# 32 unread products on TensorE in five waits of a two-layer hybrid decoder

## The chip, the cores and the metric

The kernel runs on one core of a Trainium2 chip. The metric is the device time of one execution in microseconds (us), as the median of several runs. "Before" is the kernel without the change.

## What is computed

One inference step of a decoder of two layers, on 256 prompt tokens and 8 x 4 sample tokens (288 in all), model width 1024, all in float32. Cut to its skeleton:

```python
# layer 0: attention over keys that an indexer selects, then a dense SwiGLU
q, k, v, qi, ki, wi = project(rms_norm(x)); q, k = rms_norm(q), rms_norm(k)
idx = top_k(sum_h w * relu(qi . ki))                 # 64 keys (prompt), 256 (samples)
x = x + softmax(q . k[idx]) v[idx] @ w_o
x = x + (silu(xn @ w_gate) * (xn @ w_up)) @ w_down
# layer 1: S5 state space with a GLU, then top-2-of-8 SwiGLU experts
x = x + glu(gelu(s5(xn @ w_in)) @ w_glu)
logits = xn @ w_router + b                            # (288, 8)
top_v, top_i = top_k(logits, 2); gates = softmax(top_v)
out = sum_e combine[:, e] * swiglu_e(xn)              # 8 experts, D_FF 2816
```

The samples attend to 1024 cached keys each, which lie in pages that a table names.

## The kernel before, in words

Activations lie transposed: model dimension on the 128 partitions in 8 chunks (`x`, `xn` are 128 x 8 x 288), tokens along the free axis. Weights stream through a ring of 6 slots in chunks of 128 x 1024. For most products each weight chunk and each activation is split into a high and a low part of a reduced float32 type: ScalarE casts the high part (L1247 for the layers' chunks, L1577 and L1625 for the experts'), VectorE subtracts the low part (L1708, L2232, L2307), and TensorE does three products for one (L650, L651, L652; in the experts L1145 to L1147 and L1170 to L1172). Plain float32 products, such as the q projection (L638) and all small ones, are one call each, and the profile shows each call as two records.

Every engine has its own instruction list, written out by hand in the order that it is to run, with counting semaphores between the lists. So TensorE runs its list strictly in that order, and a product put ahead of a `wait_ge` delays whatever comes after the wait if it isn't done when the wait ends. The places of TensorE's list that the change touches are these:

- `q_sums` (L773 to L787), after the q projection. Sixteen float32 products with 2 moving columns sum the squares of the prompt's queries (L779). Then TensorE waits for `q_sqb`, the squares of the samples' queries, which GpSimd makes (L2501). Then 16 small products (L785) finish the sums. ScalarE takes the root (L1347), VectorE the scales (L1899, L1900), and VectorE forms the samples' queries (L1916). TensorE goes on with the masked logits of two prompt groups (`p_logits`, L810 and L813), the logits of the first pair of samples (`s_logits`, L845 and L851), the transposes of the two prompt groups' probabilities (L822), their values (L832) and the transposes of the samples' probabilities (`s_turn`, L861). Between these stand, on VectorE in this order, the maxima of the two prompt groups (L1925, L1927), two rounds of the prompt's top-k (L1798, L1799), the two normalisations (L1934, L1936), and the samples' maximum (L1949, L1950). ScalarE does the exponentials (L1375, L1391) and the copies (L1383).
- After the last attention step (`s_back(3)`, L882) TensorE waits for `so` and `po`, and in the output projection's first chunk for the low part of the attention's output (L2037). The projection is 8 chunks of 24 products (L650 to L652).
- Between router and experts: three transposes of the logits (L1092); a wait for VectorE's top-2 choice (`route`, L2251); 8 small float32 products that count the tokens ahead of each in its expert's list (L1099, L1100, L1102); a wait for VectorE's selection matrix of expert 0 (L2265); three small products (`rows_of(0)`, L1115) that give the token numbers; then a wait of several us in which VectorE forms the indices (L2314, L2318), GpSimd gathers the tokens from device memory with an indirect DMA (L2622), and VectorE scales them (L2328); eight transposes (`gathered_turn`, L1124, four calls each half); a wait for the split of the gathered tokens (L1603, L2287).
- The experts: 8 experts of 11 pairs of units. A pair is `gate_up` (24 products of 512 columns), transposes of the hidden values (L1156) and `down` (12 products). `gate_up` of pair s+1 stands ahead of `down` of pair s.

Of the kernel before, what the change touches and what calls it, by code (L numbers as in the profile page):

```python
# [24 lines left out]
T = TP + NS  # L25
# [145 lines left out]
def build(nc, dr):  # L171
# [27 lines left out]
    ps = nc.alloc_psum_tensor("ps", [P, 8, 512], F32)  # L199

    def v(off, *dims):
        n = math.prod(dims)
        a = arena[:, off:off + n]
        if len(dims) == 1:
            return a
        names = "abcdef"[:len(dims)]
        return a.rearrange(f"p ({' '.join(names)}) -> p {' '.join(names)}", **dict(zip(names, dims)))
# [9 lines left out]
    def const(name):  # L217
        o, n = CONST[name]
        return arena[:, A_CONST + o:A_CONST + o + n]
# [9 lines left out]
    ident, pairsum, iota, before = (const(x) for x in ("ident", "pair", "iota", "before"))  # L229
# [8 lines left out]
    x, xn, rstd = v(A_X, KD, T), v(A_XN, KD, T), v(A_RS, T)  # L238
# [126 lines left out]
    def ringc(n, part):  # L365

        return ring[:, n % RING, part * CH:(part + 1) * CH].rearrange("p (k m) -> p k m", k=KD)
# [250 lines left out]
    def _(pe):  # L618
        mm = nc.tensor.matmul
# [4 lines left out]
        def norm_sum(i, k):  # L624
# [5 lines left out]
            elif k == KD - 1:  # L630
                m.then_inc(S["ss"], 1)

        def project(out, chunk, i=None):

            for k in range(KD):
                if i is not None:
                    pe.wait_ge(S["xn"], KD * i + k + 1)
                m = mm(out, chunk[:, k, :], xn[:, k, :], start=(k == 0), stop=(k == KD - 1))  # L638
            return m
# [107 lines left out]
        for bp in range(4):  # L747
            pe.wait_ge(S["relu"], bp + 1)
            for k in range(4):
                m = mm(ps[32 * k:32 * k + 32, 4, 0:SEG], wsel_t[:, bp, :], relu_s[:, bp, k * SEG:(k + 1) * SEG],  # L750
                       start=(bp == 0), stop=(bp == 3))
# [5 lines left out]
        first, rest = ringc(4, 0), ring[:, 3, :].rearrange("p (w k m) -> p w k m", w=3, k=KD)  # L757
        for i, (t0, nt) in enumerate(BLK):
            for k in range(KD):
                w = xn[:, k, t0:t0 + nt]  # L760
                if i < 2:
                    mm(ps[:, 5 + i, 0:128], w, first[:, k, :], start=(k == 0), stop=(k == KD - 1))
                    m = mm(ps[:, 5 + i, 128:512].rearrange("p (a b) -> p a b", a=3), w, rest[:, :, k, :],
                           start=False, stop=(k == KD - 1), skip_group_check=True)
                else:
                    for j in range(4):
                        m = mm(ps[32 * j:32 * j + 32, 7, 0:128], w, first[:, k, :] if j == 0 else rest[:, j - 1, k, :],
                               start=(k == 0), stop=(k == KD - 1))
# [4 lines left out]
        def q_sums():  # L773

            pe.wait_ge(S["q_sq"], 8)
            for c in range(8):
                for qk in range(2):
                    o = 448 + 16 * (c // 4) + 8 * qk + 2 * (c % 4)
                    mm(ps[:, 2, o:o + 2], sqq[:, c, qk * 128:(qk + 1) * 128], pairsum[:, 0:128:64], start=True, stop=True)  # L779
            pe.wait_ge(S["q_sqb"], 1)  # L780
            for bp in range(4):
                for b2 in range(2):
                    for p in range(2):
                        o = slice(64 * b2 + 32 * p, 64 * b2 + 32 * p + 32)
                        m = mm(ps[o, 2, 480 + bp:481 + bp], sqb[:, 2 * bp + b2, p].rearrange("q r g t -> q (r g t)"),  # L785
                               ones[:, 0:1], start=True, stop=True)
            m.then_inc(S["q_ss"], 1)  # L787
# [38 lines left out]
        def p_values(i):  # L826
            p, gh, qk = groups[i]
            pe.wait_ge(S["pt_c"], i + 1)
            for kb in range(qk + 1):
                for r in range(2):  # L830
                    n = 2 * p + r
                    m = mm(ps[64 * r:64 * r + 64, p_bank(i), 0:256], vn[:, kb, n * 64:(n + 1) * 64],  # L832
                           p_probt(i)[:, kb, r * 256:(r + 1) * 256], start=(kb == 0), stop=(kb == qk))
            m.then_inc(S["po_mm"], 1)
# [44 lines left out]
        def s_back(bp):  # L879

            pe.wait_ge(S["so_c"], bp + 1)
            nc.tensor.transpose(ps[:, 7, 384:512], out_s, ident).then_inc(S["so_t"], 1)  # L882
# [44 lines left out]
        s_values(3)  # L927
        p_values(7)
        s_back(3)

        pe.wait_ge(S["so"], 4)
        pe.wait_ge(S["po"], 8)
# [158 lines left out]
        for i in range(3):  # L1091
            m = nc.tensor.transpose(ps[:, 6, 64 * i:64 * i + 64], logit_rows[0:64, i * 128:(i + 1) * 128], ident[0:64, 0:64])  # L1092
        m.then_inc(S["xt_mm"], 1)

        pe.wait_ge(S["route"], 1)
        selm = v(M_RT + 24, 3, 8)
# [4 lines left out]
        for i, (t0, nt) in enumerate(BLK):  # L1101
            m = mm(ps[:, 7, 32:40], ones[0:nt, :], selm[0:nt, i, :], start=(i == 0), stop=(i == 2))  # L1102
        m.then_inc(S["xt_mm"], 1)

        def experts(ne, at, ids, first=False):

            units = ne * NF

            def rows_of(e):

                pe.wait_ge(S["mS"], at(1, e + 1))
                if e:
                    pe.wait_ge(S["xg_lo"], at(2, 2 * e))
                for i, (t0, nt) in enumerate(BLK):
                    m = mm(ps[:, 6, 0:4], onehot[0:nt, i, :], ids[0:nt, i, e, :], start=(i == 0), stop=(i == 2))  # L1115
                m.then_inc(S["mi_mm"], 1)

            def gathered_turn(e, hf):

                pe.wait_ge(S["xsc"], at(2, 2 * e + hf + 1))  # L1120
                if e:
                    pe.wait_ge(S["xg_lo"], at(2, 2 * (e - 1) + hf + 1))
                for k in range(4):
                    m = nc.tensor.transpose(ps[:, 6 + hf, k * 128:k * 128 + CAP],  # L1124
                                            xgn[:, (4 * hf + k) * 128:(4 * hf + k + 1) * 128], ident)
                m.then_inc(S["mg_mm"], 1)

            def gate_up(p):

                e, j = p // NPR, p % NPR  # L1130
                for f in (2 * p, 2 * p + 1):
                    if first and f < AHEAD:
                        pe.wait_ge(S["first_lo"], f + 1)
                    else:
                        pe.wait_ge(S["chunk_lo"], at(NF, C_MOE + f + 1))
                if j == 0:
                    pe.wait_ge(S["xg_lo"], at(2, 2 * e + 2))
                before_ = [i for i in range(p) if GU_BANK[i % NPR] == GU_BANK[j]]
                if before_:
                    pe.wait_ge(S["mh"], at(NPR, before_[-1] + 1))  # L1140
                hi, lo = wg_pair(p), pair_lo(p)
                o = ps[:, GU_BANK[j], :].rearrange("p (u c) -> p u c", u=2)
                for k in range(KD):
                    c = slice(k * 256, (k + 1) * 256)
                    mm(o, xg_hi[:, e % 2, k, :], hi[:, :, c], start=(k == 0), stop=False)  # L1145
                    mm(o, xg_hi[:, e % 2, k, :], lo[:, :, c], start=False, stop=False)  # L1146
                    m = mm(o, xg_lo[:, e % 2, k, :], hi[:, :, c], start=False, stop=(k == KD - 1))  # L1147
                m.then_inc(S["mgu"], 1)

            def turn(p):  # L1150

                pe.wait_ge(S["mh"], at(NPR, p + 1))
                if p:
                    pe.wait_ge(S["mt_lo"], at(NPR, p))
                for u2 in range(2):
                    m = nc.tensor.transpose(ps[:, 5, u2 * CAP:(u2 + 1) * CAP], he[:, u2, :], ident)  # L1156
                m.then_inc(S["mt_mm"], 1)

            def down(f):

                e, j = f // NF, f % NF
                pe.wait_ge(S["mt_lo"], at(NPR, f // 2 + 1))
                pe.wait_ge(S["d_lo"], at(NF, f + 1))
                if j == 0 and e:
                    pe.wait_ge(S["my"], at(2, 2 * e))
                lo = moe_slot_lo(SLOT[f % MSLOTS])[:, 2 * CH:3 * CH]
                for hf in range(2):
                    c = slice(hf * 512, (hf + 1) * 512)
                    o = ps[:, 3 + hf, :]
                    mm(o, ht_hi[:, f % 2, :], wd_of(f, units)[:, c], start=(j == 0), stop=False)  # L1170
                    mm(o, ht_hi[:, f % 2, :], lo[:, c], start=False, stop=False)  # L1171
                    m = mm(o, ht_lo[:, f % 2, :], wd_of(f, units)[:, c], start=False, stop=(j == NF - 1))  # L1172
                m.then_inc(S["used"], 1)

            rows_of(0)
            for hf in range(2):
                gathered_turn(0, hf)
            pairs = units // 2
            for s in range(pairs + 1):
                e, j = s // NPR, s % NPR  # L1180
                if s:
                    turn(s - 1)
                if s < pairs:
                    gate_up(s)
                if s:
                    down(2 * s - 2)
                    down(2 * s - 1)
                if s >= pairs:
                    continue
                if e + 1 < ne and j == J_INDEX:  # L1190
                    rows_of(e + 1)
                if e + 1 < ne and j in (J_GATHER, J_GATHER + 1):
                    gathered_turn(e + 1, j - J_GATHER)
# [1609 lines left out]
```

## Time and profile before

| | |
|---|---|
| median of 3 runs | 1417.11 us (1415.43 to 1418.02) |
| the profiled execution's own time | 1420.93 us |
| its span | 1419.3 us, 23256 instructions |
| TensorE busy | 1343.0 us, 95% of the span, mean granted clock 0.973 |
| VectorE, ScalarE, GpSimd busy | 1118.2, 848.6, 371.4 us |
| the chain that ended last | PE 88%, DVE 5%, ACT 3%, issue 2%, DMA 1% |

PE is TensorE's products, PEld its weight loads, DVE VectorE, ACT ScalarE, POOL GpSimd, SP the queue that issues most DMAs. The granted clock is a share of TensorE's full 2.4 GHz; it takes only the two levels 1.0 (2.4 GHz) and 0.5 (1.2 GHz), so that a stretch with a mean between the two holds one change. The share of busy time says little of a single stage. The experts are more than half of the span and nearly all TensorE; the change is ahead of them.

### The profile page before, as it was taken

How to read it: one execution, taken by the hardware profiler on the slowest of the kernel's cores; microseconds unless marked ns; L12 is line 12 of the kernel's file. 1: busy time of each engine (PE TensorE's matmuls, PEld its weight loads, DVE VectorE, ACT ScalarE, POOL GpSimd, SP SyncE). 2: the span in 40 equal slices, each digit the busy share in tenths (PEclk: the TensorE clock that was granted, in tenths of full speed). 3: DMA queues.
4: the chain of work that ended last, by engine and by line, in shares of the span. 5: the costliest groups of instructions: out<-in, count | busy, mean ns of one | idle time of the engine just before them, and what ended most of it. 6: DMA issues, size and time to landing. Idle time of an engine off the chain costs nothing.

```text
span 1419.3 us, 23256 instructions
## 1 busy us (share of the span) xinstructions
PE 1343.0 (95%) x8541; PEld 1125.8 (79%) x8541; DVE 1118.2 (79%) x1431; ACT 848.6 (60%) x1124; POOL 371.4 (26%) x476
## 2 busy tenths in 40 slices
PE   7898999899998998969999999999999999999996
PEld 6675588899998888957888888888888888888884
DVE  5697656866755896548988998989889989989883
ACT  5524644334444554446777777777777777777773
POOL 3444515899986010000002020020020200200000
PEclk9997999999999899969999999999999999999998
DMA  7574754355666541647999999999999999999981
GB/s 270 222 212 145 229 223 142 140 228 214 228 234 222 211 160 40 254 168 295 375 359 371 376 367 386 357 373 381 360 372 388 354 389 370 366 386 361 378 307 17
DMA packets 93530, 398.43 MB, mean 281 GB/s; under 512 B 11106, under 2 KB 32674, under 8 KB 65762
## 3 DMA queue, kind: packets, MB, share of 16 engines
q1 hardware_dynamic: 83890, 367.20, 67.9%
q0 software_dynamic: 9088, 29.37, 6.9%
q8 instruction: 71, 1.16, 0.3%
q14 instruction: 49, 0.40, 0.1%
q10 hardware_dynamic: 432, 0.30, 0.1%
HBM read 379.88 MB, written 16.95 MB: 280 GB/s over the span
## 4 chain that ended last, share of the span: by engine, by line
PE 88%; DVE 5%; ACT 3%; issue 2%; DMA 1%; POOL 1%; POOLq 0%; SPq 0%; ACTq 0%; DVEq 0%
PE ps L1147 12%; PE ps L1145 12%; PE ps L1146 11%; PE ps L650 6%; PE ps L1170 6%; PE ps L1171 6%; PE ps L652 6%; PE ps L1172 6%; PE ps L651 6%; PE ps L638 2%; PE ps L970 2%; PE ps L972 2%; PE ps L971 2%; PE ps L1156 1%; DVE ring_lo L1708 1%
## 5 line engine op out<-in xcount | busy, mean ns | idle before, releaser
L2232 DVE TENSOR_TENSOR ring_lo<-ring,split 128x2048 fp32r<-128x2048 f32 x132 | 302.9, 2295 | 56.3 <-ACT split L1577 55.7
L1145 PE MATMUL ps<-split 128*128 128x512 f32 x704 | 285.7, 406 | 1.5 <-DVE xg_lo L2287 1.5
L1147 PE MATMUL ps<-split,xg_lo 128*128 128x512 f32 x704 | 279.1, 396 | 0.0
L1577 ACT CAST split<-ring 128x2048 fp32r<-128x2048 f32 x132 | 251.1, 1903 | 0.0
L1708 DVE TENSOR_TENSOR ring_lo<-ring,chunk_hi 128x1024 fp32r<-128x1024 f32 x109 | 145.9, 1338 | 103.4 <-ACT chunk_hi L1247 103.1
L1247 ACT CAST chunk_hi<-ring 128x1024 fp32r<-128x1024 f32 x109 | 114.3, 1048 | 179.1 <-PE ps L652 147.1
L1146 PE MATMUL ps<-ring_lo,split 128*128 128x512 f32 x528 | 207.0, 392 | 0.0
L652 PE MATMUL ps<-xn_lo,chunk_hi 128*128 128x288 f32 x544 | 163.1, 300 | 0.0
L1147 PEld LDWEIGHTS ps<-split,xg_lo 128*128 128x128 f32 x704 | 132.8, 189 | 30.9
L1145 PEld LDWEIGHTS ps<-split 128*128 128x128 f32 x704 | 132.9, 189 | 27.9 <-issue 1.9
L2307 DVE TENSOR_TENSOR ring_lo<-ring,chunk_hi 128x1024 fp32r<-128x1024 f32 x130 | 153.0, 1218 | 2.5 <-ACT chunk_hi L1625 2.5
L2632 POOL DMA_INDIRECT y<-arena x8 | 15.8, 1978 | 517.0 <-DVE arena L2336 455.2
L1170 PE MATMUL ps<-chunk_hi,split 128*128 128x512 f32 x348 | 137.8, 396 | 0.0
L1172 PE MATMUL ps<-chunk_hi,split 128*128 128x512 f32 x348 | 137.4, 395 | 0.0
L650 PE MATMUL ps<-xn_hi,chunk_hi 128*128 128x288 f32 x416 | 127.2, 306 | 9.9 <-DVE ring_lo L1708 6.3
L1625 ACT CAST chunk_hi<-ring 128x1024 fp32r<-128x1024 f32 x130 | 130.2, 1053 | 0.0
L651 PE MATMUL ps<-xn_hi,ring_lo 128*128 128x288 f32 x416 | 124.4, 299 | 0.0
L1146 PEld LDWEIGHTS ps<-ring_lo,split 128*128 128x128 f32 x528 | 99.7, 189 | 20.6
L2232 DVE TENSOR_TENSOR more_lo<-arena,split 128x2048 fp32r<-128x2048 f32 x42 | 96.3, 2294 | 17.3 <-ACT split L1577 17.0
L1610 ACT ACTIVATE arena<-ps 128x256 f32<-128x256 f32 x88 | 33.8, 385 | 123.8 <-PE ps L1147 123.8
L1171 PE MATMUL ps<-ring_lo,split 128*128 128x512 f32 x264 | 104.5, 396 | 0.0
L652 PEld LDWEIGHTS ps<-xn_lo,chunk_hi 128*128 128x128 f32 x544 | 104.5, 192 | 0.0
(383 smaller groups left out, 2771.3 us busy)
## 6 DMA issues: line engine op xcount, KB each, us to landing
ring<-wmoe SPq DMA_DIRECT2D x132, 1024.0 KB, 7.4
ring<-wmoe SPq DMA_DIRECT2D x132, 512.0 KB, 7.3
ring<-wpre SPq DMA_DIRECT2D x40, 1536.0 KB, 7.0
arena<-wmoe SPq DMA_DIRECT2D x44, 1024.0 KB, 7.6
arena<-wmoe SPq DMA_DIRECT2D x44, 512.0 KB, 7.3
ring<-ck SPq DMA_DIRECT2D x40, 128.0 KB, 3.2
s_b<-arena POOLq DMA_DIRECT2D x8, 640.0 KB, 3.4
arena<-s_b SPq DMA_DIRECT2D x8, 640.0 KB, 5.1
```

Of the source, the lines that this page charges most:

```text
L650: mm(out, chunk_hi[:, c % 2, w], hi[:, k, :], start=(k == 0), stop=False)
L651: mm(out, lo[:, w], hi[:, k, :], start=False, stop=False)
L652: m = mm(out, chunk_hi[:, c % 2, w], x_lo[:, k, :], start=False, stop=(k == KD - 1))
L1145: mm(o, xg_hi[:, e % 2, k, :], hi[:, :, c], start=(k == 0), stop=False)
L1146: mm(o, xg_hi[:, e % 2, k, :], lo[:, :, c], start=False, stop=False)
L1147: m = mm(o, xg_lo[:, e % 2, k, :], hi[:, :, c], start=False, stop=(k == KD - 1))
L1170: mm(o, ht_hi[:, f % 2, :], wd_of(f, units)[:, c], start=(j == 0), stop=False)
L1171: mm(o, ht_hi[:, f % 2, :], lo[:, c], start=False, stop=False)
L1172: m = mm(o, ht_lo[:, f % 2, :], wd_of(f, units)[:, c], start=False, stop=(j == NF - 1))
L1577: cp(wg_hi(f), moe_slot(slot)[:, 0:2 * CH]).then_inc(S["chunk_hi"], 1)
L1708: V.tensor_tensor(ring_lo[:, n % RING, w], ring[:, n % RING, w], chunk_hi[:, c % 2, :], ALU.subtract).then_inc(S["chunk_lo"], 1)
L2232: V.tensor_tensor(moe_slot_lo(slot)[:, c], moe_slot(slot)[:, c], wg_hi(f), ALU.subtract).then_inc(S["chunk_lo"], 1)
```

## The change

A helper `keep_warm` issues a number of float32 products with the identity as the stationary operand and chunk 0 of `x` (128 x 288) as the moving one. They write a PSUM bank whose content has been read, and nobody reads them. There is no new wait and no new semaphore. There are 32 products in six calls.

```diff
+        def keep_warm(bank, count):
+            for _ in range(count):
+                mm(ps[:, bank, 0:T], ident, x[:, 0, :], start=True, stop=True)
...
                     mm(ps[:, 2, o:o + 2], sqq[:, c, qk * 128:(qk + 1) * 128], pairsum[:, 0:128:64], start=True, stop=True)
+            keep_warm(0, 6)
             pe.wait_ge(S["q_sqb"], 1)
...
         s_back(3)
+        keep_warm(2, 5)
         pe.wait_ge(S["so"], 4)
...
         m.then_inc(S["xt_mm"], 1)
+        keep_warm(2, 4)
         pe.wait_ge(S["route"], 1)
...
         m.then_inc(S["xt_mm"], 1)
+        keep_warm(2, 2)
...
             rows_of(0)
+            if first:
+                keep_warm(2, 13)
             for hf in range(2):
                 gathered_turn(0, hf)
+            if first:
+                keep_warm(2, 2)
             pairs = units // 2
```

## Rows read from the trace of the kernel before

**Rows 1.** The page's part on the span in 40 equal slices.
```profile
PE   7898999899998998969999999999999999999996
PEclk9997999999999899969999999999999999999998
```
**Rows 2.** Who waited for whom on PE: us in total, times, longest us.
```profile
PE ps L1124 <- DVE arena L2328: 6.8, 1, 6.8
PE ps L785 <- POOL arena L2501: 3.3, 1, 3.3
```
**Rows 3.** Stretches: length, busy us and instructions by engine, PEclk, DMA share, GB/s.
```profile
124.00:126.00 2.00, 0.86 (x8) 0.77 (x7) 1.93 (x3) 0.00 (x0) 1.88 (x5) 0.69 0.34 101
140.00:142.00 2.00, 2.00 (x9) 0.70 (x8) 0.42 (x1) 1.81 (x3) 1.07 (x2) 0.54 0.78 248
188.00:190.00 2.00, 0.00 (x0) 0.00 (x0) 1.80 (x8) 0.96 (x2) 0.00 (x0) 0.91 1.04 442
196.00:198.00 2.00, 2.00 (x15) 2.00 (x15) 0.84 (x2) 1.05 (x1) 0.00 (x0) 0.89 0.65 277
616.00:617.00 1.00, 0.00 (x0) 0.00 (x0) 0.84 (x6) 0.98 (x2) 0.00 (x0) 0.65 0.00 0
640.00:641.00 1.00, 1.00 (x5) 0.78 (x4) 0.71 (x1) 0.00 (x0) 0.00 (x0) 0.91 0.00 0
```
**Rows 4.** Instructions in order of time: start, us, engine, line; full clock, q projection.
```profile
108.24 11.94 PE L638 MATMUL ps<-arena,ring 128*128 128x288 f32 x48
```
**Rows 5.** The same (in brackets: idle before, releaser), query sums to the samples' transposes.
```profile
121.12 3.73 PE L779 MATMUL ps<-arena 128*128 128x2 f32 x32 [0.94 <-ACT arena L1342]
128.20 0.60 PE L785 MATMUL ps<-arena 128*32 128x1 f32 x32 [3.34 <-POOL arena L2501]
129.83 0.98 DVE L1916 TENSOR_SCALAR arena<-arena 64x128 f32<-64x128 f32 x4
130.97 0.69 DVE L1925 TENSOR_REDUCE arena<-ps 128x4 f32<-128x512 f32 x1 [0.17 <-PE ps L813]
133.09 0.69 DVE L1925 TENSOR_REDUCE arena<-ps 128x4 f32<-128x512 f32 x1 [1.23 <-PE ps L813]
138.18 1.97 PE L822 MATMUL ps<-arena 128*128 128x128 f32 x8
138.31 1.26 DVE L1949 TENSOR_REDUCE arena<-ps 128x1 f32<-128x1056 f32 x1 [0.73 <-PE ps L851]
140.67 1.24 ACT L1391 ACTIVATE arena<-ps,arena 128x1056 f32<-128x1056 f32 x1
142.05 1.20 PE L861 MATMUL ps<-arena 128*128 128x128 f32 x9
163.29 1.04 PE L822 MATMUL ps<-arena 128*128 128x128 f32 x8
```
**Rows 6.** The same, around the start of the output projection.
```profile
190.35 0.58 PE L650 MATMUL ps<-ao_hi,chunk_hi 128*128 128x288 f32 x1 [2.67 <-DVE ao_lo L2037]
196.89 0.29 PE L651 MATMUL ps<-ao_hi,ring_lo 128*128 128x288 f32 x1
197.29 0.30 PE L651 MATMUL ps<-ao_hi,ring_lo 128*128 128x288 f32 x1
```
**Rows 7.** The same, between router and experts.
```profile
618.03 0.60 PE L1100 MATMUL ps<-arena 128*128 128x8 f32 x2 [2.31 <-DVE arena L2251]
623.49 1.53 PE L1115 MATMUL ps<-arena 128*128 128x4 f32 x6 [1.16 <-DVE arena L2265]
631.79 1.97 PE L1124 MATMUL ps<-arena 128*128 128x128 f32 x8 [6.78 <-DVE arena L2328]
635.25 0.77 PE L1145 MATMUL ps<-split 128*128 128x512 f32 x1 [1.49 <-DVE xg_lo L2287]
642.67 0.39 PE L1146 MATMUL ps<-more_lo,split 128*128 128x512 f32 x1
642.91 0.40 PE L1147 MATMUL ps<-split,xg_lo 128*128 128x512 f32 x1
```

## The prediction

> **What bounds the kernel now.** I read the slices first [rows 1]: TensorE is busy in nine tenths or more almost everywhere, and the granted clock dips in a few slices only. So TensorE sets the time, and of its waits only those that the change fills matter here. The list of its waits is headed, as far as the change is concerned, by 6.8 us ahead of L1124 and 3.3 us ahead of L785 [rows 2]; the instructions in order of time give, in brackets, the other four: 2.7 us ahead of the output projection's first L650 [rows 6], 2.3 ahead of L1100, 1.2 ahead of L1115, 1.5 ahead of the first L1145 [rows 7]. They sum to 17.8 us. None of them is shortened by the change: they end on GpSimd, VectorE and a gather. What can change is the speed of TensorE after them. The stretches [rows 3] show where its clock is at the low level of 1.2 GHz. A mean of 0.69 in 124 to 126 us puts 1.24 us at 0.5, so the fall is at 124.8; 0.54 in 140 to 142 puts the rise at 141.8. That is 17.0 us at the low level (place A, query sums). Likewise 189.6 to 196.4, 6.8 us (B, output projection), and 616.3 to 640.2, 23.9 us (C, router to the first expert pair). In all 47.7 us.
>
> In A the fall came while TensorE did the 2-column products of L779 and before its wait began; in B 2.0 us after the last work; in C about 0.6 us after it, behind a stretch of small products. So a fall follows a while of thin work and not only idleness.
>
> **What the products cost.** The q projection is the same form (128*128 weights, 128x288 moving, float32, two records each): 48 records in 11.94 us [rows 4], so 0.50 us a product at the full clock. At the low level the nearest row is L822, eight records in 1.97 us against 1.04 [rows 5], less the 0.1 us that the last one's end adds 1.87 against 0.94 to 1.02: a factor of 1.85 to 2.0, so 0.93 to 1.0 us a product. I take 0.93. Against the waits, at full clock: 6 products 3.0 us in 3.3; 5 products 2.5 in 2.7; 4 products 2.0 in 2.3; 2 products 1.0 in 1.2; 13 products 6.5 in 6.8; 2 products 1.0 in 1.5. All fit. At the low clock none fit: 5.6 in 3.3, 4.65 in 2.7, 3.7 in 2.3, 1.9 in 1.2, 12.1 in 6.8, 1.9 in 1.5. So the sum hangs on the level at which each group runs, and for how long. What is queued behind a group is TensorE's own next step and whoever waits for that: ScalarE's root in A, VectorE's sum in B, its index work and the gather in C. The groups add no DMA, no semaphore and nothing on another engine's list.
>
> How soon does full work raise the clock? In B dense work began at 190.35 and the rise was at 196.4, 6.1 us later [rows 3, 6]; in the first expert pair 635.25 and 640.2, 4.95 us [rows 3, 7]. I take 5.5 us of dense products.
>
> **Place A.** The fall at 124.8 is where L779 ends (121.12 + 3.73 = 124.85) [rows 3, 5], so the six products probably run at the low level nearly whole: until about 130.45, and the clock is up from there. L785, now at 128.20, starts 2.25 us late and ends 130.95. From there the order behind it is a chain on VectorE and no longer on TensorE: root and scales took 1.0 us (from L785's end at 128.80 to L1916 at 129.83), L1916 1.0. Then come the two maxima, two rounds of top-k and two normalisations: between L1916's end at 130.81 and L1949 at 138.31 stood 7.5 us, of which 0.17 + 1.23 + 0.73 = 2.1 were VectorE waiting for the slow TensorE [rows 5], so 5.4 to 5.5 us of work. L1949 with its small follower takes 1.5 us, and ScalarE's L1391 1.3 us. 130.95 + 1.0 + 1.0 + 5.5 + 1.5 + 1.3 = 141.25, against the start of L861 at 142.05: +0.8 us gained, and TensorE's own work in between (twice as fast) lies beside it. I take +0.7. Bounds: had the clock not fallen, the chain would begin 2.25 us earlier and gain 2.9 us; if the clock isn't raised by the products either, all comes 2.3 us late. Take from here on that the rest of attention moves along.
>
> **Place B.** Products from 187.7 (the first L650 at 190.35 less its 2.67 us of idle time) end at 190.2, and the first L650 starts at 190.35 as before, but at the full clock, if the clock is up when they begin; it was. The first chunk's 24 products and a little of the second ran from 190.35 to 196.4 at the low level. At the full level a product takes a third of the 0.40 us between two L651 [rows 6], 0.133 us, against 0.24 (6.05 us for 25): 25 x 0.133 = 3.3 us. Gained 6.05 - 3.3 = 2.75, I take +2.7. Bounds: nothing, if the clock falls all the same, down to -2.0 us if it does so at once (4.65 in 2.7); above, 3.0.
>
> **Place C.** The fall is at 616.3, about 0.6 us into the wait [rows 3, 7]. With four products there from 615.7 the thin stretch ends earlier. I take it that the clock then holds over most of the small products. L1100 to L1102, 16 records, took 4.3 us (618.03 until the 1.16 us of idle time ahead of 623.49 begins, 622.33) [rows 7]. At the rate of L779, 32 records in 3.73 [rows 5], they take 1.9 us plus 0.3 for the last one: 2.1 us less if the clock stays up throughout, nothing if it doesn't; I take +1.5. L1115 took 1.53 us for six records and at the full clock 0.8: between 0 and +0.7, I take +0.3. By then 3 us of thin work have passed and the clock is likely down, as it went in A after the 3.7 us of L779. The 13 products begin low: 5.5 us for 5.9 of them, 3.55 us for the other 7.1, 9.05 us in a wait of 6.8: -2.3 us. (All low: -5.3 us; all full: 0.) Then L1124, eight records in 1.97 us [rows 7]; the same form at the full clock is L822's 1.04 [rows 5]: +0.9. The last two products fit. The first pair's `gate_up` ran from 635.25 to about 643.3; 24 products at the 0.24 us between the last two [rows 7] take 5.6 to 5.9 us: +2.15. Sum of C: 1.5 + 0.3 - 2.3 + 0.9 + 2.15 = +2.55 us. Bounds: all full 2.1 + 0.7 + 0.9 + 2.15 = +5.9; all groups late (4 low -1.4, 2 low -0.7, 13 at 5.5 us low -2.3, then +3.05): -1.4.
>
> **The sum.** 0.7 + 2.7 + 2.55 = 5.95 us, about 6. The profiled execution took 1420.93 us, 1.6 over its span and 3.8 over the median of the runs; it would take 1415.0, and the median goes from 1417.1 to 1411.2. The experts behind carry it to the end: they are TensorE's, and their pairs follow from the first `gate_up`'s end.
>
> The Trainium skill (TensorE: Matmul & The Clock Gate, Terms) prices low-clock time at that time multiplied by one minus the granted share. By that rule, as an estimate, the three places together are worth 23.9 us. The rows above disagree with it as a gain, since much of the 47.7 us lies over waits for other engines.
>
> **Rivals.** (1) *The products raise the clock too late in A and C.* For it: in A dense-looking work of TensorE from 128.2 to 141.8 didn't raise the clock for 13.6 us, and the fall in A comes ahead of the first product. Then A is -2.3, C -1.4, B +2.7: 1.0 us slower, 1418; with one of the two late only, 1413 to 1415. Between these, about 1416: no measurable change. Against: the work in A was narrow (128x32 weights, 128 columns).
> (2) *Unread products with the identity don't count as work for the clock.* All groups run low: A -2.3, B -2.0, C -1.4 -0.7 -5.3 -0.4: 12.1 us slower, 1429. It decides at the 13 products: from the eighth on at the low clock they outlast the gather. For it: the L822 and L861 work, also by the identity, stands in A's low stretch. Against: the rise at 141.8 has just L822 and L832 ahead of it. Milder forms of it (B falls too, 13 products mostly low) end at 1421 to 1423. Beside it, the same page (Part 4) says that transposes don't engage the full clock as other work does; the products here are plain ones, and no row shows them.
> (3) *TensorE alone set these stretches.* All 47.7 us at double speed give 23.9 us: 1393. Against: in A the chain on VectorE, in C the gather and the six waits, 17.8 us, stay. A mild form, with the clock never falling in A and C: 2.9 + 2.7 + 5.9 = 11.5 us, 1405.6.
>
> **Chances.** Forecast (3 to 9 us gained): 0.60. Rival 3 and its mild form: 0.07. Rival 1, within 2.8 us either way: 0.22. Rival 2 with its milder forms: 0.11. A measurement of this kernel tells 0.2%, 2.8 us, from no change; so faster 0.67, same 0.22, slower 0.11. The range reaches from 1406.0 (near the mild form of rival 3) to 1417.0 (most of rival 1). It also covers that low stretches further down, which the change doesn't touch, may come out a little longer or shorter when all before them moves.
>
> **What would show it.** In the changed profile: the granted clock at 1.0 through 188 to 198 and a first L650 that still starts about 2.7 us after L882; L785 about 2 us later against L779, and L861 a little earlier; L1124 starting more than 6.8 us after L1115's end, by 2 us or so, and 1.0 us long; no low clock in the first `gate_up`, 6 us long. The forecast is wrong if the 13 products fit (then more is gained) or if they last over 11 us; if B's stretch is still low; or if the stretches after B or before 600 us take back what was gained.

## The result, and the profile after

The kernel with the 32 products takes 1412.72 us in the median of 11 runs (1409.63 to 1414.07), against 1416.83 us (1414.83 to 1418.45) for the kernel before, run beside it. The ratio is 0.9967, with a 95% interval of 0.996 to 0.9975: 4.7 us faster by the ratio, 3.5 to 5.7 by the interval. A second series gave 0.9953 (0.994 to 0.9966), 6.7 us. The forecast was 5.95 us and 1411.2: a little above the first interval, inside the second. The six groups of products fill six waits, not the five that the title counts.

The page of the profiled execution after (1413.71 us, span 1412.0), in 40 slices, beside [rows 1]:

```profile
PE   7999999899998998989999999999999999999996
PEclk9998999999999999999999999999999999999998
```

The deep dips of the granted clock are gone; the slice that was 6 between router and experts is a 9. Who waited for whom on PE, beside [rows 2]:

```profile
PE ps L1133 <- DVE arena L2341: 2.9, 1, 2.9
PE ps L828 <- DVE arena L1949: 1.4, 2, 1.1
```

The waits are filled, but not removed, and two stand out. L1133, the gathered tokens' transposes, still waits 2.9 us behind its 13 products. L828, the transposes of the prompt's probabilities, now waits for VectorE's normalisation (L1936 before, L1949 here), where before TensorE was the late one. (Line numbers are up to 13 higher than before.)

The start of each landmark on TensorE in the two profiles, and the time between them, gives where the span went:

| from one landmark to the next | before, us | after, us | difference |
|---|---|---|---|
| start to the query sums (L779, now L784) | 121.12 | 118.07 | -3.05 |
| to the samples' first transposes (L861, L867) | 20.93 | 22.39 | +1.46 |
| to the output projection (L650, L655) | 48.30 | 48.30 | 0 |
| to the logits' transposes (L1092, L1099) | 424.98 | 421.12 | -3.86 |
| to the first hidden transposes (L1156, L1165) | 28.90 | 27.03 | -1.87 |
| to the end of the span | 775.07 | 775.09 | 0 |

The first line lies ahead of every added product. A low stretch of the clock from 49.7 to 53.1 us, which this execution of the kernel before had and this one after had not, explains at most half of its 3.4 us, 1.7; what made the rest isn't shown. One profile against one is off by such things: the profiles differ by 7.2 us, the medians by 4.1. The -3.86 isn't the projection alone either: the low stretches further down, between 455 and 555 us, sum to 17.1 us before and 10.2 after, with another of 3.4 us at 262.

The instructions in order of time (start, us, engine, line) after, at the three places, to be read against [rows 5], [rows 6] and [rows 7]:

```profile
118.07 5.99 PE L784 MATMUL ps<-arena 128*128 128x2 f32 x32 [0.94 <-ACT arena L1355]
123.92 5.87 PE L636 MATMUL ps<-arena 128*128 128x288 f32 x12
129.73 0.43 PE L791 MATMUL ps<-arena 128*32 128x1 f32 x32
140.46 1.20 PE L867 MATMUL ps<-arena 128*128 128x128 f32 x9 [0.73 <-ACT arena L1404]
...
185.93 2.59 PE L636 MATMUL ps<-arena 128*128 128x288 f32 x10
188.76 0.37 PE L655 MATMUL ps<-ao_hi,chunk_hi 128*128 128x288 f32 x1 [0.24 <-DVE ao_lo L2050]
...
610.21 2.21 PE L636 MATMUL ps<-arena 128*128 128x288 f32 x8
614.97 1.24 PE L636 MATMUL ps<-arena 128*128 128x288 f32 x4
616.20 0.92 PE L1124 MATMUL ps<-arena 128*128 128x4 f32 x6
617.05 6.57 PE L636 MATMUL ps<-arena 128*128 128x288 f32 x26
619.89 1.05 POOL L2635 DMA_INDIRECT arena<-tokens,arena  x1 [85.98 <-DMA tokens<-arena]
626.51 1.32 PE L1133 MATMUL ps<-arena 128*128 128x128 f32 x8 [2.89 <-DVE arena L2341]
627.67 2.01 PE L636 MATMUL ps<-arena 128*128 128x288 f32 x4
```

L636 is the helper; two records are one product. At the sums six products take 5.87 us, at the projection five take 2.59, in the gather 13 take 6.57. Stretches of the same profile (length, busy us by engine, PEclk, DMA share, GB/s) give the clock beside [rows 3]:

```profile
118.00:120.00 2.00, 1.93 (x14) 1.93 (x14) 1.96 (x2) 0.02 (x1) 1.94 (x3) 0.80 0.21 62
128.00:130.00 2.00, 2.00 (x37) 1.19 (x35) 0.00 (x0) 0.00 (x0) 1.04 (x2) 0.64 0.92 262
188.00:190.00 2.00, 1.76 (x12) 1.33 (x11) 0.61 (x2) 0.00 (x0) 0.00 (x0) 1.00 1.01 424
627.00:628.00 1.00, 0.99 (x7) 0.72 (x6) 0.30 (x2) 0.72 (x2) 0.00 (x0) 0.89 1.03 418
631.00:632.00 1.00, 1.00 (x5) 0.77 (x5) 1.00 (x1) 1.00 (x1) 0.00 (x0) 0.90 0.00 0
```

At the sums the clock fell at 119.2, before the first product, and was up again at 129.4, just as the last one ended. At the projection it never fell. Between router and experts it stayed up through the small products and through all 13, and fell only at 627.8, 1.3 us after TensorE had gone on from the 2.9 us in which it had nothing left to fill; it came back at 631.2, in the first `gate_up`.

### The profile page after: what moved, and what is told of

It is laid out like the page before. It is cut to its first block, busy times and chain, and to the rows that moved or that the text cites. A ratio compares the mean times of both kernels' runs of the same rounds, so it can differ in the third digit from the quotient of the medians.

```text
span 1412.0 us, 23384 instructions
## 1 busy us (share of the span) xinstructions
PE 1349.3 (96%) x8605; PEld 1129.2 (80%) x8605; DVE 1120.0 (79%) x1431; ACT 848.5 (60%) x1124; POOL 370.5 (26%) x476
## 3 DMA queue, kind: packets, MB, share of 16 engines
q1 hardware_dynamic: 83890, 367.20, 68.4%
## 4 chain that ended last, share of the span: by engine, by line
PE 87%; DVE 5%; ACT 4%; issue 2%; DMA 1%; SPq 0%; POOLq 0%; ACTq 0%; DVEq 0%
PE ps L1156 12%; PE ps L1154 12%; PE ps L1155 11%; PE ps L655 6%; PE ps L1179 6%; PE ps L1180 6%; PE ps L1181 6%; PE ps L657 6%; PE ps L656 6%; PE ps L643 2%; PE ps L977 2%; PE ps L979 2%; PE ps L978 2%; PE ps L1165 1%; DVE ring_lo L1721 1%
## 5 line engine op out<-in xcount | busy, mean ns | idle before, releaser
L1156 PE MATMUL ps<-split,xg_lo 128*128 128x512 f32 x704 | 278.3, 395 | 0.0
L1156 PEld LDWEIGHTS ps<-split,xg_lo 128*128 128x128 f32 x704 | 132.3, 188 | 31.1
L655 PE MATMUL ps<-xn_hi,chunk_hi 128*128 128x288 f32 x416 | 127.1, 306 | 8.6 <-DVE ring_lo L1721 5.0
L1155 PEld LDWEIGHTS ps<-ring_lo,split 128*128 128x128 f32 x528 | 99.5, 189 | 20.7
L2245 DVE TENSOR_TENSOR more_lo<-arena,split 128x2048 fp32r<-128x2048 f32 x42 | 96.3, 2293 | 17.3 <-ACT split L1590 17.1
```

The costliest lines, as they stand in the source:

```text
L655: mm(out, chunk_hi[:, c % 2, w], hi[:, k, :], start=(k == 0), stop=False)
L2245: V.tensor_tensor(moe_slot_lo(slot)[:, c], moe_slot(slot)[:, c], wg_hi(f), ALU.subtract).then_inc(S["chunk_lo"], 1)
```

## The experiments

The theory: the products change nothing but the clock; each place is worth what TensorE, at full level, gains behind it, less what the products outlast the wait. "Thin" work below means products with few moving columns. The rivals: a place gives all that its low stretch seems to cost, or the clock is not what bounds it. First each place alone.

**Only the six at the query sums (only_sums).**

```diff
-        keep_warm(2, 5)
-        keep_warm(2, 4)
-        keep_warm(2, 2)
-                keep_warm(2, 13)
-                keep_warm(2, 2)
```

> Six products at the query sums alone, none elsewhere. Theory (the clock falls during the two-column sums, so the products run at the low level and outlast the wait by about 2.3 us, and VectorE's chain behind them gives back about that): within 1.5 us of the kernel before, ratio 0.999 to 1.001. In the trace the products take 5.6 to 5.9 us, or 3.0 us if the clock is still up. Rival (the place gives the 2 to 3 us that the low stretch seems to cost): 1.5 to 3 us faster, 0.998 to 0.9985.

Measured: 0.9998 (0.9988 to 1.0009), no change. The profile:

```profile
119.56 4.67 PE L784 MATMUL ps<-arena 128*128 128x2 f32 x32 [0.94 <-ACT arena L1348]
124.09 5.56 PE L636 MATMUL ps<-arena 128*128 128x288 f32 x12
129.58 0.43 PE L791 MATMUL ps<-arena 128*32 128x1 f32 x32
140.31 1.20 PE L867 MATMUL ps<-arena 128*128 128x128 f32 x9 [0.73 <-ACT arena L1397]
```

Again the clock is down before the products begin, they take 5.56 us in a wait of some 3.3, and L867 waits for ScalarE's exponential, the end of VectorE's chain. From the first sum to L867 it took 20.75 us here. The same stretch took 19.4 to 20.9 us, 20.0 in the mean, in eight profiles without these products (the kernel before and seven experiments), and 19.1, 19.1, 20.7, 20.75 and 22.4, 20.4 in the mean, in five with all six. The theory holds: within the interval, 1.7 us faster to 1.3 us slower, the place is worth nothing.

**Only the five at the output projection (only_projection).** The other five calls are left out.

> Five products ahead of the output projection alone. Theory (they fit the wait, the clock stays up and the first chunk runs at full level): 2.5 to 2.9 us faster, ratio 0.998 to 0.9982, the first L650 still 2.7 us behind the last attention step. Rival (the gain is given back where VectorE or GpSimd bound the feed-forward layer): under 1 us faster.

Measured: 0.9981 (0.9972 to 0.9991), 2.7 us faster.

```profile
186.75 2.59 PE L636 MATMUL ps<-arena 128*128 128x288 f32 x10
189.58 0.37 PE L655 MATMUL ps<-ao_hi,chunk_hi 128*128 128x288 f32 x1 [0.24 <-DVE ao_lo L2043]
...
188.00:192.00 4.00, 3.76 (x24) 3.17 (x23) 1.25 (x4) 0.72 (x2) 0.00 (x0) 1.00 0.99 416
```

The products end 0.24 us ahead of the release, and the first chunk runs at the full level. The theory holds. The gain is not the same in every execution: of five profiles with nothing added there, three show the fall (6.8 us low in the kernel before and in only_router, 3.4 in only_gather) and two show none. Of the eight profiles with the five products none shows it.

**Only the four and two between router and token numbers (only_router).**

> Four and two products between router and expert 0's token numbers, none in the gather. Theory (the token numbers are ready earlier, but the gather then waits for the token store to land and runs beside a weight load, so nothing is won): within 1 us of before, ratio 0.9993 to 1.0007. The gather starts on the landing of the token store. Rival (the small products at full clock shift the gather and all behind it): 1.8 to 2.5 us faster, 0.9982 to 0.9987.

Measured: 0.999 (0.9982 to 0.9999), 1.4 us faster, between theory and rival and told apart from neither. The profile:

```profile
618.41 1.37 PE L1122 MATMUL ps<-arena 128*128 128x4 f32 x6
621.49 1.05 POOL L2629 DMA_INDIRECT arena<-tokens,arena  x1 [86.25 <-DVE arena L2325]
627.57 1.97 PE L1131 MATMUL ps<-arena 128*128 128x128 f32 x8 [7.80 <-DVE arena L2335]
```

L1122 starts 7.3 us after the logits' transposes, where it was 8.2. The transposes behind the gather start 9.2 us after it, where it was 8.3. What the first half wins, the second gives back: from the logits' transposes to the first hidden transposes it took 29.1 us, against 28.4 to 29.3 in the five profiles with no product there. This profile stands for the theory in time; in cause only in part. The gather is shown released by VectorE and not by the token store; but its data came 5.3 us after its issue, where it was 4.3.

**Only the 13 and two around the gather (only_gather).**

> Thirteen and two products around the gather alone. Theory (the products start at the low level behind the small products, last about 9 us in a wait of 6.8, and then the transposes and the first gate_up run at the full level): 2.3 us late and 3.0 us gained, so 0 to 1.5 us faster, ratio 0.999 to 1.0. Rival (the clock is up within the wait at little cost): 2.5 to 3 us faster, 0.998.

Measured: 0.9997 (0.9989 to 1.0006), no change. That leaves the rival's 0.998 out.

```profile
617.61 1.53 PE L1120 MATMUL ps<-arena 128*128 128x4 f32 x6 [1.16 <-DVE arena L2274]
619.07 9.26 PE L636 MATMUL ps<-arena 128*128 128x288 f32 x26
628.17 1.04 PE L1129 MATMUL ps<-arena 128*128 128x128 f32 x8
...
617.00:618.00 1.00, 0.39 (x2) 0.39 (x3) 0.56 (x3) 0.00 (x0) 0.00 (x0) 0.50 1.08 393
624.00:625.00 1.00, 1.00 (x4) 0.73 (x3) 0.00 (x0) 0.00 (x0) 0.33 (x1) 0.73 0.29 115
```

With no product ahead of them the 13 start at the low level and last 9.26 us, as the prediction worked out for C (9.05). L1129 starts 10.6 us after L1120 instead of 8.3, 2.3 us late, and the stretch to the first hidden transposes is 28.1 us, 0.8 less than before's 28.9. In the profiles the two groups need one another: each alone leaves that stretch at 28.1 and 29.1 us, both together took it to 25.2, 25.6, 26.2 and 27.0 us in four profiles, 26.0 in the mean, 3.0 below the 29.0 in the mean of the five without. The measured times don't show it: the two alone give 1.4 and 0.4 us, and the change less its other two places 4.7 - 0.3 - 2.7 = 1.7 us (3.7 by the second series). So this is not settled.

**All but the six at the sums (all_but_sums).**

> The change without the six products at the query sums. Theory (that place gives nothing on average): as the whole change within 1 us, ratio to before 0.996 to 0.9975. Rival (the place costs its 2.3 us when the clock is down): 1 to 2 us faster than the whole change, 0.9955.

Measured: 0.9968 (0.9955 to 0.9982). The same as the change, as after only_sums it had to be. In its profile the clock doesn't fall at all between 600 and 650 us.

The granted clock of every run, not of the profiled ones alone, shows what low time was worth at each place. The time at the low level is twice the share that is missing from 1.0, times the span:

| run | mean granted clock, beside before's | less low time, us | half of it | faster by the ratio, us |
|---|---|---|---|---|
| only_sums | 0.9794, 0.9755 | 11 | 5.5 | 0.3 |
| only_projection | 0.9774, 0.9755 | 5 | 2.7 | 2.7 |
| only_router | 0.9772, 0.9755 | 5 | 2.4 | 1.4 |
| only_gather | 0.9781, 0.9755 | 7 | 3.7 | 0.4 |
| all_but_sums | 0.9839, 0.9768 | 20 | 10 | 4.5 |

At the projection the time gained is half of the low time that went, as it has to be where TensorE alone sets the stretch. At the sums 11 us less at the low level brought nothing: the products outlast their wait, and VectorE's chain bounds what follows.

**The sums' products spread among the sums (spread_sums).** This was to show that the thin sums bring the clock down and can be kept from it.

```diff
+                if c % 2:
+                    keep_warm(0, 1)
-            keep_warm(0, 6)
+            keep_warm(0, 2)
```

> All 32 products, but those at the query sums spread: one behind every fourth of the sixteen two-column sums, the last two behind them all. Theory (the clock falls because the sums are thin work, so full products among them hold it up): the granted clock stays at 1.0 through the sums and the logits, no product outlasts the wait by more than 0.5 us, and the whole is 1.5 to 2.5 us faster than the change, ratio to before 0.995 to 0.9957. Rival (VectorE's chain bounds the stretch whatever the clock): the same as the change, 0.9967.

Measured: 0.9986 (0.9974 to 0.9999), slower than the change's 0.9967 if anything, and not faster; the rival's "the same as the change" isn't ruled out. The stretches of its profile:

```profile
118.00:120.00 2.00, 2.00 (x17) 1.89 (x16) 1.97 (x2) 0.00 (x0) 1.94 (x2) 0.94 0.22 66
124.00:126.00 2.00, 2.00 (x10) 1.86 (x10) 0.00 (x0) 0.00 (x0) 2.00 (x5) 0.50 0.39 116
140.00:142.00 2.00, 1.89 (x12) 0.77 (x11) 0.87 (x4) 1.93 (x3) 1.07 (x2) 0.94 0.83 213
```

My theory fell here. The clock went down at 119.8 with a product among the sums, and the products at the end, 3.2 us of them, didn't bring it back; it came back at 140.2, and the stretch took 24.7 us, the longest of all. Six in one block raised the clock as they ended; the same number broken up by thin work did not, in this one execution.

**The weight load behind the gather (late_load, and late_load_alone without any product).** In the profile after, the gather was issued 1.9 us after its token numbers (L2331 ends at 617.9), released by the landing of the token store, and its data were there 5.8 us later; before it was 0.9 us after them and 4.3 us. A 1.5 MB load stood between.

```diff
-        unit_load(MSLOTS - 1, MSLOTS - 1)
         sp.wait_ge(S["xin"], 16)
+        unit_load(MSLOTS - 1, MSLOTS - 1)
```

> All 32 products, and SP's load of the eighth weight unit moved from ahead of the gather to behind it. Theory (with the change the gather is bound by DMA: it waits for the token store and then shares the DMA engines with that 1.5 MB load): the gather's landing follows its issue by 4.2 us or less instead of 5.5, the wait ahead of L1133 shrinks by 1 to 2 us, and the whole is 1 to 2 us faster than with all 32 products alone, ratio to the kernel before 0.9955 to 0.996. Rival (the gather's own latency, not the load beside it): the same as the change, 0.9967.

> The kernel before, with no product added, and only that load moved behind the gather. Theory: before the change the gather waited for the token numbers and the load had nearly landed, so it gains under 0.7 us, ratio 0.9995 to 1.0. Rival (the load slows the gather there too): 1 to 2 us faster, 0.9987 to 0.9993.

Measured with the products: 0.9978 (0.9966 to 0.9991), no better than the change. Alone: 1.0009 (0.9996 to 1.0021), no change. The profile with the products does show what was expected of the place:

```profile
620.29 1.05 POOL L2635 DMA_INDIRECT arena<-tokens,arena  x1 [86.13 <-DMA tokens<-arena]
624.53 1.42 DVE L2341 SCALAR_TENSOR_TENSOR arena<-arena 128x512 f32<-128x512 f32 x2 [5.08 <-DMA arena<-tokens,arena]
625.34 1.32 PE L1133 MATMUL ps<-arena 128*128 128x128 f32 x8 [1.42 <-DVE arena L2341]
```

The gather lands 4.2 us after its issue, L1133 waits 1.4 us in place of 2.9, and the whole stretch takes 24.7 us. The other profiles agree on the load: the gather's data took 5.25 to 5.9 us in the six where the four and two products brought the token numbers forward and the load stood ahead of it, and 4.2 to 4.6 in the other eight. That this doesn't appear in the measured time isn't explained by these runs.

**More products in the gather (gather_19).** 13 became 19, as 2.9 us were left over.

> The change with 19 products in the gather instead of 13. Theory (in the changed kernel the gather's end is set by DMA, the 13 products end 2.9 us before it, and the idle time lets the clock fall again in some executions): the six more products cost nothing when the clock is up, since 6 x 0.5 us end by the landing, and they keep the clock up for the first gate_up; 0 to 1.5 us faster than the change, L1133 not later than 9.5 us after L1124. Rival (the 13 were right and more outlast the gather, as they do when the clock is low at their start): 1 to 3 us slower than the change.

Measured: 0.9981 (0.9968 to 0.9993) beside the change's 0.9953 on the same chip: 4 us slower than the change, and by the change's first series, 0.9967, 2 us. The rival was right in the direction; the size is as uncertain as that.

```profile
618.19 11.17 PE L636 MATMUL ps<-arena 128*128 128x288 f32 x38
621.17 1.05 POOL L2635 DMA_INDIRECT arena<-tokens,arena  x1 [86.18 <-DMA tokens<-arena]
629.20 1.03 PE L1133 MATMUL ps<-arena 128*128 128x128 f32 x8
...
618.00:620.00 2.00, 2.00 (x6) 1.52 (x7) 1.56 (x13) 0.00 (x0) 0.00 (x0) 0.60 0.96 238
620.00:622.00 2.00, 2.00 (x6) 1.41 (x5) 0.26 (x2) 0.00 (x0) 0.83 (x1) 0.55 0.99 401
```

The clock fell at 618.4, just as they began. They take 11.17 us, L1133 starts 11.9 us after the token numbers' products instead of 10.3, and the clock is up from 621.8 anyway. The stretch took 27.6 us, 1.6 more than the mean of the four with 13; the rest of the 4 us isn't explained.

**An earlier token store (early_store), and the change once more (change_again).** The change without the six products, with the load behind the gather and ScalarE's last two copies (which release the token store) ahead of a 1.28 us table load.

```diff
-        a(small[:, 2:3], eps, ACT.Exp)
         to_natural(6)
         to_natural(7)
+        a(small[:, 2:3], eps, ACT.Exp)
```

> The change without the products at the query sums, with the eighth unit's load behind the gather, and with ScalarE's last two copies for the token store ahead of a 1.28 us table load instead of behind it, so that the token store goes out earlier. Theory (token store and load bound the gather in the changed kernel): the gather starts within 0.9 us of the token numbers (L2331) and lands 4.2 us later; the stretch from the logits' transposes to the first hidden transposes takes 23.5 to 24.5 us (28.9 before, 27.0 with the change); the whole is 2 to 3 us faster than the change, ratio to before 0.9945 to 0.9955. Rival (what the profile shows there is not what the unprofiled runs do, as with the late load): the same as the change.

> The change itself, all 32 products, on the chip of the three others of this call, so that they can be set against it. Expected 0.996 to 0.9975 of the kernel before. Where the clock falls and rises should differ from the first profile (the low stretch between 627 and 632 us came in that one alone of the profiles with all groups), since each execution meets the clock in another phase.

Measured: 0.9949 (0.9936 to 0.9962) for this version, 0.9953 (0.994 to 0.9966) for the change beside it. The two can't be told apart, and the best version found is no better than the change.

```profile
616.88 8.02 PE L636 MATMUL ps<-arena 128*128 128x288 f32 x26
618.66 1.05 POOL L2634 DMA_INDIRECT arena<-tokens,arena  x1 [86.23 <-DVE arena L2330]
624.74 1.04 PE L1132 MATMUL ps<-arena 128*128 128x128 f32 x8
```

The gather now follows its numbers by 0.9 us and its data are there at 622.9. But in this execution the clock had fallen before the 13 products, which last 8.02 us, and L1132 waits for them and not for the gather: the stretch took 25.9 us, not the 23.5 to 24.5 expected. In the profile of change_again it took 26.2, with the 13 products at 8.07 us.

**Transposes in place of the products (transposes_projection).** Only at the projection, ten float32 transposes of 128 columns.

```diff
-        keep_warm(2, 5)
+        for _ in range(10):
+            nc.tensor.transpose(ps[:, 2, 0:128], x[:, 0, 0:128], ident)
```

> Only at the output projection, and ten float32 transposes of 128 columns of x in place of the five products, as long as these (2.6 us). Theory (work is work: the clock holds up under transposes too): 2.5 to 2.9 us faster than before, ratio 0.998 to 0.9983, granted clock 1.0 through the first chunk. Rival (transposes do not count as work for the clock): the clock falls as before within the first chunk or ahead of it and the ratio is 0.9995 to 1.0005.

Measured: 0.9989 (0.9978 to 1.0), between the two expectations. I had sized the transposes wrongly: each is one record of 0.13 us, and ten took 1.26 us and not 2.6.

```profile
184.31 1.26 PE L936 MATMUL ps<-arena 128*128 128x128 f32 x10
187.14 0.38 PE L655 MATMUL ps<-ao_hi,chunk_hi 128*128 128x288 f32 x1 [1.57 <-DVE ao_lo L2044]
...
186.00:188.00 2.00, 0.86 (x6) 0.90 (x7) 0.99 (x2) 0.27 (x1) 0.00 (x0) 1.00 0.93 383
```

The clock held, but it also held in two profiles with nothing there, so one profile settles nothing. The Trainium skill (TensorE: Matmul & The Clock Gate, Part 4) says that transposes don't engage the full clock as other work does; this run neither bears that out nor refutes it.

## Why the prediction was right, and where it was not

- *What the products cost.* 0.50 us at full level was predicted, 2.59 / 5 = 0.52 and 6.57 / 13 = 0.505 measured. At the low level 0.93 to 1.0 predicted, 0.98 measured as a mean over six of which the last ran partly at full level (5.87 / 6), and 3.23 / 3 = 1.08 for three wholly at the low level in spread_sums. So I took too little with 0.93: a product takes 1.0 or a little more.
- *Place A, +0.7.* The mechanism was right: the clock falls before the products, they outlast the wait, and the order behind them becomes VectorE's (L828 waits 1.4 us for it). The size was not: 0.9998, and the two means 20.0 and 20.4 us, say 0 to -0.4 us. One term that failed is the kernel before's own length of this stretch: 20.93 us in the profile that I worked from is at the long end of the eight, so that I compared with an unlucky execution. Another is the step that the rest of attention moves along: from the first sum to the projection it took 68.4 us in the mean of the eight and 69.2 in that of the five. In the profile after the stretch to the samples' transposes was even 1.46 us longer, as the thin sums themselves ran low (5.99 us against 3.73 in [rows 5]).
- *Place B, +2.7.* Right in mechanism, and 2.7 us measured alone (1.3 to 4.0). The forecast took a fall of 6.8 us for certain; the runs' clocks show 5 us less low time in the mean, so that there is some luck in the exact size.
- *Place C, +2.55.* Near in size, by luck in part: 3.0 us in the means of profiles, 1.7 and 3.7 by the two series. In the profile after, L1124 starts 1.8 us earlier behind the logits' transposes and is 0.6 shorter (1.5 and 0.3 were forecast), the gather takes 2.6 back, and behind it come 2.0 of the 3.05 us, as the clock fell once more. The step on the 13 products was wrong in cause for the first profile: I had them start low and last 9.05 us; they ran at the full level, fitted, and L1133 was late by 2.6 us all the same (9.4 us after L1124's end instead of 6.8) because the gather waited for the token store and shared DMA with a weight load. That a faster router makes the token store late is what I had not weighed. In late_load, all_but_sums and spread_sums too they take 6.57 us at the full level; of the profiles with both groups only change_again and early_store have the 13 start low (8.07 and 8.02 us). So the delay of 2.3 us that I forecast came for another reason.
- *The sum.* The four places alone give 0.3 + 2.7 + 1.4 + 0.4 = 4.8 us by their ratios, the change 4.7 by its own. They add up, within an uncertainty of about 1.3 us each. Against 4.7 the forecast's 5.95 us is 1.25 high: 0.4 of it in term A, which rests on an unlucky profile, and 0.85 in term C. The second series, 6.7 us, would put it 0.75 low, so that no finer account is shown.
- *Rivals.* Rival 1 was half right: in A the products come too late to win anything, though the 2.3 us that it charged there lie outside only_sums' interval; in C they don't. Rival 2 (the products don't count for the clock) is refuted: the clock came up within the block in A in all five profiles with the six, came up within the 13 products when they began low, and never fell at B in the eight with the five. In C it was low for 20.5 to 23.9 us in the five profiles without products and for 0 to 6.8 us in the seven with both groups. Rival 3: low time in the first 660 us fell from 68.3 to 27.3 us between the two profiles; half of that, 20.5 us, is what the Trainium skill's rule (TensorE: Matmul & The Clock Gate, Terms) would price it at, and 4 to 7 us came. As a gain the rule is far too high here, since much of the low time lay over waits and over VectorE's chain; at the projection alone it fits, 2.7 us.

## What to carry to other kernels

Products that nobody reads paid where the wait is short, full work comes right behind it, and the clock is still up when they begin: at the output projection they cost nothing and gave back half of the next low stretch. Behind thin work the clock may be down already, and each of them then takes twice as long. Too many cost time (19 for 13: 2 to 4 us); whether fewer than 13 would have been better wasn't tried. Less time at the low clock isn't yet less time: at the sums 11 us less of it gave nothing. And ask what is late next: here it was VectorE's chain at one place and a store and a gather at another.

## What was not expected of the hardware

The place of the low stretches changes from one execution to the next with nothing changed in the program. The stretch from the sums to the samples' transposes took 19.4 to 20.9 us in eight profiles of the same code there; a low stretch at 48 to 54 us came in the kernel before, all_but_sums, only_projection and late_load, and one that began between 261 and 270 us in the change and nine others. Each is 3.4 us long, so as an estimate worth at most half of that, and several can come or go together: a single profile can't price a change of this size. What decides when products raise the clock stays open: it rose behind or within one unbroken block (A, and the 13 where they begin low), and not, in the one profile of it, with six broken up by thin sums.
